# Turning alpha with four full transposes in a chunked RWKV-7 prefix

## The diff under test

Sixteen 64x64 matmuls against an identity, which wrote head a=0 to bank V0 and head a=1 to bank A0 with its chunks in swapped halves, become four 128x128 transposes, which write both heads to bank V0 with no swap. ScalarE's one 128x512 copy becomes three: head a=0 in one of 128x256, head a=1 in two of 64x256, each from one partition half to the other. The waits are as before; the mark `alpha_t{u}` follows the third copy.

```diff
                     before(tl_dve, "kp1")
-                    for f in range(PAIRS):
-                        for a, c in ((0, 0), (1, 1), (1, 0), (0, 1)):
-                            t0 = u * P + c * CH
-                            mm = T.matmul(ps[place64(a, c), (V0, A0)[a], f * HD:(f + 1) * HD], al[half64(a), f, t0:t0 + CH], ident[half64(a), half64(a)],
-                                          start=True, stop=True)
-                    mm.then_inc(tl_pe.mark(f"alpha{u}"), 1)
-                    for name, bank, src in (("beta", A0 + 1, be), ("v", Z, vz)):
+                    for name, bank, src in (("alpha", V0, al), ("beta", A0 + 1, be), ("v", Z, vz)):
                         if name == "v" and u == 0:
                             pe.wait_ge(*pre_dve.done(b, "zs8"))
                         for f in range(PAIRS):
...
                         after(tl_pe, f"alpha{u}")
                         before(tl_pe, f"turn{u}")
-                        copy(f"alpha_t{u}", at[:, u, :].rearrange("p (f a k) -> p a f k", f=PAIRS, a=2),
-                             ps[:, V0:A0 + 1, 0:PAIRS * HD].rearrange("p a (f k) -> p a f k", f=PAIRS))
+                        to, turned = at[:, u, :].rearrange("p (f a k) -> p a f k", f=PAIRS, a=2), ps[:, V0, :].rearrange("p (f a k) -> p a f k", f=PAIRS, a=2)
+                        S.activation(to[:, 0], turned[:, 0], ACT.Copy)
+                        for c in range(2):
+                            o = S.activation(to[place64(1, c), 1], turned[tok64(c), 1], ACT.Copy)
+                        o.then_inc(tl_act.mark(f"alpha_t{u}"), 1)
                         after(tl_pe, f"v{u}")
```

## The computation

```python
def rwkv7_scan(r, decay, k, v, kk, a):
    def step(state, inp):
        r_t, w_t, k_t, v_t, kk_t, a_t = inp
        sa = jnp.einsum('bhvk,bhk->bhv', state, -kk_t)
        state = (state * w_t[:, :, None, :]
                 + sa[..., None] * (kk_t * a_t)[:, :, None, :]
                 + v_t[..., None] * k_t[:, :, None, :])
        y = jnp.einsum('bhvk,bhk->bhv', state, r_t)
        return state, y
    ...
```

## Baseline

| what | before |
|---|---|
| device time, median of 3 runs (us) | 857.98 (856.21 to 861.24) |
| the profiled execution: span of its slowest core (us) | 851.8 |
| TensorE busy, share of the span | 90% |
| VectorE busy | 58% |
| ScalarE busy | 50% |
| mean granted TensorE clock, that core | 0.972 |
| TensorE's share of the chain that ended last | 76% |

### One profiled run, no edit

The page is one execution under the profiler, slowest core; times in us unless marked ns, Lnnn a source line. Parts: engine busy times, 40 slices in busy tenths (PEclk is TensorE's granted clock), DMA queues, the critical chain, the costliest instruction groups (busy, mean ns, idle before and its releaser), DMA issues.

```text
span 851.8 us, 34436 instructions; the slowest of 8 cores (846.1 to 851.8 us)
## 1 busy us (share of the span) xinstructions
PE 769.7 (90%) x15876; PEld 690.7 (81%) x15876; DVE 491.8 (58%) x813; ACT 428.6 (50%) x795; POOL 111.6 (13%) x217
## 2 busy tenths in 40 slices
PE   2979998998998998999998898897789999999995
PEld 2878887887987987887987897786579898989874
DVE  5465456466555566555655645735656565656666
ACT  4873463562652653743734621433465364545465
POOL 1070140140140140131210200121000000000000
PEclk9999999999998999999999899899899999999998
DMA  8730030030020020110022124014336656565851
GB/s 206 203 100 22 5 101 5 4 102 4 7 99 5 18 87 5 50 55 5 3 78 78 52 65 102 3 31 148 119 116 180 216 161 211 174 205 166 229 163 78
DMA packets 49564, 77.88 MB, mean 91 GB/s; under 512 B 4331, under 2 KB 35980, under 8 KB 49420
## 3 DMA queue, kind: packets, MB, share of 16 engines
q1 hardware_dynamic: 47376, 74.84, 29.2%
q10 hardware_dynamic: 2044, 0.84, 0.6%
HBM read 74.41 MB, written 1.64 MB: 89 GB/s over the span
## 4 chain that ended last, share of the span: by engine, by line
PE 76%; DVE 13%; issue 5%; ACT 4%; DMA 1%; SPq 0%; ACTq 0%; DVEq 0%
PE pre_ps L495 8%; PE pre_ps L496 6%; PE pre_ps L497 6%; PE pre_ps L580 6%; PE pre_ps L1674 5%; PE pre_ps L1677 5%; PE pre_ps L1678 5%; PE pre_ps L1709 4%; PE pre_ps L1706 4%; PE pre_ps L1710 4%; PE pre_ps L642 2%; DVE pre_up L1034 2%; DVE pre_xs L1070 2%; PE pre_ps L553 2%; DVE pre_ax L1036 2%
## 5 line engine op out<-in xcount | busy, mean ns | idle before, releaser
L495 PE MATMUL pre_ps<-pre_h_hi,pre_w_hi 128*128 128x256 f32 x576 | 182.6, 317 | 9.5 <-DVE pre_vz L969 4.7
L497 PE MATMUL pre_ps<-pre_h_hi,pre_w_lo 128*128 128x256 f32 x576 | 165.8, 288 | 2.0 <-issue 2.0
L496 PE MATMUL pre_ps<-pre_h_lo,pre_w_hi 128*128 128x256 f32 x576 | 166.0, 288 | 1.1 <-issue 1.1
L495 PEld LDWEIGHTS pre_ps<-pre_h_hi,pre_w_hi 128*128 128x128 f32 x576 | 112.5, 195 | 20.1 <-DVE pre_vz L969 4.9
L496 PEld LDWEIGHTS pre_ps<-pre_h_lo,pre_w_hi 128*128 128x128 f32 x576 | 113.3, 197 | 1.7 <-issue 1.7
L497 PEld LDWEIGHTS pre_ps<-pre_h_hi,pre_w_lo 128*128 128x128 f32 x576 | 113.1, 196 | 1.2 <-issue 1.2
L2008 DVE TENSOR_TENSOR w_first<-raw,w_first 128x1024 fp32r<-128x1024 f32 x55 | 67.0, 1221 | 30.6 <-ACT w_first L1793 30.4
L1793 ACT ACTIVATE w_first<-raw 128x1024 fp32r<-128x1024 f32 x55 | 57.9, 1054 | 43.0 <-PE pre_ps L1674 39.9
L580 PE MATMUL pre_ps<-pre_xs,pre_ax 32*32 32x32 f32 x5120 | 55.5, 194 | 18.6 <-DVE pre_ax L1036 9.3
L580 PEld LDWEIGHTS pre_ps<-pre_xs,pre_ax 32*32 32x32 f32 x5120 | 49.3, 105 | 27.3 <-DVE pre_ax L1036 14.6
L750 ACT ACTIVATE pre_shifted<-pre_ps,par 128x256 f32<-128x256 f32 x72 | 33.9, 470 | 66.1 <-PE pre_ps L497 65.8
(11 more groups left out here) (310 smaller groups left out, 1823.2 us busy)
## 6 DMA issues: line engine op xcount, KB each, us to landing
raw<-in_w_ff_up SPq DMA_DIRECT2D x32, 512.0 KB, 4.0
raw<-in_w_ff_down SPq DMA_DIRECT2D x32, 512.0 KB, 4.5
pre_xt<-in_x_t SPq DMA_DIRECT2D x32, 256.0 KB, 3.7
pre_xt<-in_w_in SPq DMA_DIRECT2D x11, 512.0 KB, 5.0
raw<-in_w_out SPq DMA_DIRECT2D x8, 512.0 KB, 5.4
raw<-in_w_gate SPq DMA_DIRECT2D x8, 512.0 KB, 3.7
pre_kkr<-in_x SPq DMA_DIRECT2D x6, 512.0 KB, 3.6
pre_cum<-in_x SPq DMA_DIRECT2D x6, 512.0 KB, 4.7
```

Of the source, the lines that this page charges most:

```text
L495: T.matmul(dst, wh, hi[:, k, :], start=(k == 0), stop=False)
L496: T.matmul(dst, wh, lo[:, k, :], start=False, stop=False)
L497: mm = T.matmul(dst, wl, hi[:, k, :], start=False, stop=(k == DK - 1))
```

## Measured

The edit cost 0.79% of the run time.

The kernel after took 867.24 us (median of 9 runs, 865.12 to 871.11). In the same measurement the kernel before took 862.34 us (9 runs, 854.99 to 882.84). The ratio is 1.0079, with a 95% interval of 1.0049 to 1.0109: slower by about 0.8%, which is 6.8 us of 860. Every ratio in this document is taken over the fast runs of both kernels, leaving out the chip's slower state, and so isn't quite the quotient of the medians (here 1.0057).

What follows compares the result with a forecast made beforehand. TensorE was taken as the limit where the change acts. Its 1 to 3 us saved, less 0.5 to 1 us for the later copy of v, with ScalarE's longer copy hidden, net about 1.5 us: 856.5 us, range 852.5 to 860.5.

Steps and rivals of the forecast that it cites:

- The step that failed: At the fronts: TensorE, running fronts back to back with projection matmuls, is the limit, so shorter work there saves time.
- TensorE's saving of 1 to 3 us: Alpha's turning at 16 fronts: 0.06 to 0.11 us less each, up to 0.2 us at the first; 1 to 3 us.
- ScalarE's copy ends just ahead of beta's: Before the score: alpha's three copies end near 250.9 us, VectorE's beta copy at 251.03 us, so the longer copy is hidden.
- The price of 0.5 us for each front: On ScalarE: one 0.60 us copy becomes three, some 1.1 us; 0.5 us more each time, 8 us in all.
- the copy of v: On ScalarE behind alpha's copies: starts 0.1 to 0.3 us later, with the next block's first scaling; 0.5 to 1 us allowed.
- The strongest way to the other side: At most fronts the third copy outlasts beta's, delaying each score some 0.35 us; about 863 us; slower by over 0.5%: 0.12.

## Afterwards

### Why the prediction was wrong

**What it said.** Four transposes are a little shorter on TensorE than sixteen small matmuls, ScalarE's longer copy is hidden behind VectorE's copy of beta, and so the kernel gains about 1.5 us: 856.5 us, within 852.5 to 860.5, slower by over 0.5% with a chance of 0.12. Measured were 867.24 us and a ratio of 1.0079 (1.0049 to 1.0109), slower by about 6.8 us.

**The main cause.** The change takes 56 of TensorE's instructions out of each front (the step that turns alpha, beta and v), 896 in all, and this moves the places where TensorE runs to the end of a refill of 256 instructions. Divide the work on the sequence's prefix into seven blocks, 0 to 6, from the first front of one tail to that of the next. In the kernel after, such ends fall into, or close behind, the dense 32x32 matmuls of the triangular solve in blocks 0, 1, 4 and 5. TensorE idles there for 1 to 2.4 us at a time with no semaphore behind it, and the granted clock then falls from 2.4 to 1.2 GHz for several us. Time at low clock in the seven blocks rose from 11.5 to 30.2 us per core and the blocks' span from 430.6 to 439.7 us, with no loss before or behind them; blocks 0, 1, 4 and 5 grew by 2.6 to 4.7 us each, and blocks 2 and 3, which lost their stalls, shrank by 1.7 and 2.9 us. The proof is a shift by instructions that do nothing: with 128 of them (half of a refill) put in once where TensorE waits at the start, the kernel after ran at 0.9986 of the kernel before (0.9963 to 1.0009); with 256 (a whole refill, which puts every end back where it was) at 1.0055 (1.0027 to 1.0083); with 40 at 1.0010 (0.9983 to 1.0036).

**The step that failed** is the one that took TensorE's stretch around the fronts as the whole of what the change does there, so that fewer and shorter instructions could only gain. The sum had no term for where the removed instructions leave the later ones; that term measured some 7 to 9 us of loss against the 1.5 us of gain forecast. The hint stood in the trace of the kernel before: two idle pieces of 1.97 and 1.81 us put down to "issue", 256 instructions apart, with a granted clock of 0.58 and 0.56 right behind them. Of the seven blocks only this one and the last were so hit.

**TensorE's saving of 1 to 3 us** was right in direction and at best at the low end. The four transposes of alpha held TensorE for 0.49 us in the second front of a tail, where the small matmuls had held it for 0.62 us: 0.13 us less, a little more than the 0.06 to 0.11 us forecast for a front. The second front reached its score 0.10 us sooner (1.96 against 2.06 us from the first alpha matmul, in most tails), and the projection matmuls behind the front came 0.19 us sooner (2.13 against 2.31 us). For the first front of a tail up to 0.2 us was put in, and nothing came: it took 1.78 us between projection matmuls in both kernels, since the transposes of v wait for a value from VectorE, now 0.21 us long. Over the eight tails that makes 0.8 to 1.5 us (an estimate from these figures).

**ScalarE's copy ends just ahead of beta's:** nearly so. It ended at 257.24 us and beta's at 257.20 us, against the forecast of 0.13 us ahead. With one copy in place of three the score came another 0.08 us sooner. The price of 0.5 us for each front held (0.38 us and 0.77 us for the three, where one took 0.60 us), and so did the copy of v, forecast 0.1 to 0.3 us later: it started 1.88 us behind the second front's first alpha matmul, 1.75 us before the change.

**The strongest way to the other side** was named as the third copy holding up each score, with 863 us. The direction came true, that mechanism did not: the third copy held the score by 0.08 us in the second front of a tail and not at all in the first, where 0.35 us each was named. With the three copies alone and the small matmuls kept, the ratio was 1.0029 (0.9994 to 1.0063), and with the transposes alone and one copy (which leaves out the swap of the second head's chunks, so the state is another one), 1.0056 (1.0028 to 1.0085). The larger part of the loss comes with TensorE's program.

**What stays open.** How the 9.1 us of the blocks divide between the stalls themselves and the slow clock behind them isn't settled. The 9.1 us are from one trace of each kernel, that of the kernel before from a quick run (856.21 us); the ratio makes it 6.8 us. The stalls of over 1.05 us grew by 3.7 us, and the added 18.7 us at half clock could cost up to 9.4 us (an estimate); but the kernel shifted by half of a refill had 20.9 us at low clock and still a span of 430.6 us. Nor is it settled whether ScalarE's copies cost anything of their own, as their interval reaches 1. Against a large cost speak the blocks without stalls or drops: blocks 0, 4 and 5, all but clean (at most 0.4 us at low clock) both in the kernel before and in the kernel after shifted by half of a refill, took 180.2 us in sum before and 179.0 us with the transposes and the three copies. Why a stall of 1.64 us in block 2 of the kernel before left the clock up, in seven of eight cores, and one of the same length in other blocks did not, wasn't found.

### What to carry to other kernels

Where TensorE runs hundreds of tiny matmuls in a row, look in the chain and the waits for idle time put down to "issue", and count the matmuls between such pieces: if the count repeats with the size of a refill (256 instructions here, 128 matmuls with their weight loads), then any edit that adds or removes instructions ahead of that stretch can move the time, here by 0.8%, whatever it does itself. Before such an edit is judged, run it with a few idle instructions in a place where the engine waits anyway, at two or three counts, one of them a whole refill as the control. The filler has to be cheap: 64 matmul instructions of 128x2 took 13.45 us and hid the effect.

### What the runs showed of the hardware that was not expected

- TensorE stalled for 1 to 2.4 us by the ends of 256-instruction refills, while DMA was otherwise almost idle: 0.02 to 0.03 of the DMA engines' time between 152 and 160 us of the kernel after.
- Most such stalls in or by the solve were followed by the clock at 1.2 GHz, in the same blocks on nearly all cores: blocks 0, 4 and 5 in 8 of 8 cores of the kernel after, block 3 in 8 of 8 cores of the kernel before. The Trainium skill says in "TensorE: Matmul & The Clock Gate", section "HAM oscillation — how this bites in real kernels", that idle pieces between groups of matmuls bring the lower clock back; there they come from waits for data. The traces here agree that the lower clock follows idle pieces, as at 153.62 us of the kernel after, with the difference that nothing waited for data.
- Thirty-two idle 32x32 matmuls more or less at the start moved the time of a kernel of some 860 us by 0.7% (0.9986 against 1.0055 of the kernel before).
